# Six layers of a float32 model on one core: when PSUM banks, weight parts and norm factors are released

**Profile.** One profiled execution on the slowest core, in us unless ns is written; L12 is line 12 of the kernel. 1 busy time (PEld: TensorE's weight loads), 2 busy tenths in 40 slices (PEclk: granted clock), 3 DMA queues, 4 the chain that ended last, 5 costly groups with the idle time before them and its releaser, 6 DMA issues.

```text
span 2968.2 us, 36120 instructions
## 1 busy us (share of the span) xinstructions
PE 2844.1 (96%) x13540; PEld 2363.5 (80%) x13540; DVE 1490.6 (50%) x2015; ACT 931.0 (31%) x1291; POOL 1128.6 (38%) x461
## 2 busy tenths in 40 slices
PE   6999999999999999998999999989999989999997
PEld 5888877888787888876888878977888878788886
DVE  4544547875765544037443057647443066564412
ACT  3333424663313222234222233323222231332222
POOL 1343224102342544432444433223444434344443
PEclk9999989999999999999999999989999999999998
DMA  7564223001232333331333322212333322233332
GB/s 260 171 191 144 65 81 118 29 22 57 78 94 63 113 99 94 104 112 57 99 99 99 100 84 77 65 52 84 93 98 99 102 79 97 78 100 94 96 99 92
DMA packets 106121, 284.95 MB, mean 96 GB/s; under 512 B 38669, under 2 KB 38797, under 8 KB 104675
## 3 DMA queue, kind: packets, MB, share of 16 engines
q1 hardware_dynamic: 99360, 257.64, 28.7%
q10 hardware_dynamic: 6643, 25.64, 2.4%
HBM read 280.98 MB, written 8.85 MB: 98 GB/s over the span
## 4 chain that ended last, share of the span: by engine, by line
issue 62%; POOL 24%; PE 12%; POOLq 1%; DVE 0%; DMA 0%; ACT 0%; ACTq 0%; DVEq 0%
POOL w_lo L576 24%; PE ps L422 4%; PE ps L424 4%; PE ps L423 4%; DMA hot<-in_onehot 0%; POOLq L575 0%; POOLq L165 0%; PE ps L590 0%; DVE x L2105 0%; DVE tmp L2099 0%; PE ps L467 0%; ACT w_hi L415 0%; PE ps L462 0%; PE ps L459 0%; ACTq L1216 0%
## 5 line engine op out<-in xcount | busy, mean ns | idle before, releaser
L576 POOL TENSOR_TENSOR w_lo<-w_raw,w_hi 128x1024 fp32r<-128x1024 f32 x452 | 1127.7, 2499 | 1826.2 <-ACT w_hi L415 1826.1
L422 PE MATMUL ps<-u_hi,w_hi 128*128 128x512 f32 x2240 | 891.3, 398 | 53.6 <-DVE u_lo L1909 35.0
L423 PE MATMUL ps<-u_lo,w_hi 128*128 128x512 f32 x2240 | 882.1, 394 | 0.0
L424 PE MATMUL ps<-u_hi,w_lo 128*128 128x512 f32 x2240 | 881.8, 394 | 0.0
L415 ACT ACTIVATE w_hi<-w_raw 128x1024 fp32r<-128x1024 f32 x452 | 474.7, 1054 | 817.9 <-PE ps L424 788.3
L422 PEld LDWEIGHTS ps<-u_hi,w_hi 128*128 128x128 f32 x2240 | 427.2, 191 | 150.8 <-DVE u_lo L1909 37.6
L423 PEld LDWEIGHTS ps<-u_lo,w_hi 128*128 128x128 f32 x2240 | 427.2, 191 | 89.6 <-issue 1.9
L424 PEld LDWEIGHTS ps<-u_hi,w_lo 128*128 128x128 f32 x2240 | 426.2, 190 | 90.0
L424 PE MATMUL ps<-h_hi,w_lo 128*128 128x512 f32 x704 | 278.4, 395 | 0.0
L422 PE MATMUL ps<-h_hi,w_hi 128*128 128x512 f32 x704 | 278.4, 395 | 0.0
L423 PE MATMUL ps<-h_lo,w_hi 128*128 128x512 f32 x704 | 278.3, 395 | 0.0
(11 more groups left out here) (288 smaller groups left out, 3358.6 us busy)
## 6 DMA issues: line engine op xcount, KB each, us to landing
w_raw<-in_stream SPq DMA_DIRECT2D x452, 512.0 KB, 3.6
late_ring<-in_ada_late ACTq DMA_DIRECT2D x32, 512.0 KB, 5.2
ada_ring<-in_ada SPq DMA_DIRECT2D x8, 1024.0 KB, 7.8
dilated_bias_rows<-dilated_bias SPq DMA_DIRECT2D x18, 244.1 KB, 5.7
band_a<-dilated_bias_rows SPq DMA_DIRECT2D x96, 28.0 KB, 2.0
x<-in_x SPq DMA_DIRECT2D x8, 256.0 KB, 5.7
bias_rows<-bias_scratch ACTq DMA_DIRECT2D x4, 512.0 KB, 7.6
out_yT<-x SPq DMA_DIRECT2D x8, 256.0 KB, 2.0
```

The source lines that it names most:

```text
L422: nc.tensor.matmul(o, w[0], v[0], start=start, stop=False)
L423: nc.tensor.matmul(o, w[0], v[1], start=False, stop=False)
L424: return nc.tensor.matmul(o, w[1], v[0], start=False, stop=stop)
L576: nc.gpsimd.tensor_tensor(w_lo[:, s, :], w_raw[:, s, :], w_hi[:, s, :].bitcast(F32), ALU.subtract).then_inc(lo_ready, 1)
```

**Timings so far.**

- time, median of 3 runs (lowest to highest): 2971.45 us (2968.43 to 2975.7)
- the profiled execution: time, span: 2970.09 us, 2968.2 us
- TensorE matmuls busy: 2844.1 us, 96%
- TensorE weight loads busy: 2363.5 us, 80%
- VectorE busy: 1490.6 us, 50%
- GpSimd busy: 1128.6 us, 38%
- ScalarE busy: 931.0 us, 31%
- mean granted TensorE clock: 0.971 of full

**Reference program.**

```python
def _rms(x, g):
    y = xf * lax.rsqrt(jnp.mean(xf * xf, axis=-1, keepdims=True) + EPS)
    return (y * g).astype(x.dtype)

def _conv_mixer(xn, w_in, w_conv, w_out):
    gate_b, gate_c, hx = jnp.split(xn @ w_in, 3, axis=-1)
    u = gate_c * hx
    up = jnp.pad(u, ((0, 0), (1, 1), (0, 0)))
    conv = w_conv[0] * up[:, :-2] + w_conv[1] * up[:, 1:-1] + w_conv[2] * up[:, 2:]
    return (gate_b * conv) @ w_out

# pooling: centred window means of 2, 4, 8, 16 tokens minus x, a 256x256 product per group, a scale
# attention: p = softmax(q k + bias); a = p[:, :, 0] - lam * p[:, :, 1]; o = _rms(a v, subln_g)
# each layer: x = x + _rms(mixer(_rms(x, g[0])), g[1]); x = x + _rms(swiglu(_rms(x, g[2])), g[3])
```

**Patch.** The convolution banks get a semaphore of their own, counted at the third reading of each tile. A new `group_high_first` runs the 16 matmuls with the high weight part before it waits for the low part; it is used for the one query group of the first attention block that the first round sends through `a_project`, and for the fifth output group of the differential attention. The split of one weight chunk moves up in ScalarE's order, ahead of the bias copy. The factor behind the pooling layer is made in columns, in bank 7, like the others. In the heads, VectorE makes the previous head's outputs ahead of the second block's probabilities.

```diff
--- before.py
+++ after.py
@@ -349,6 +349,7 @@
     g_silu = sem("g_silu")
     h_done = sem("h_done")
     conv_done = sem("conv_done")
+    conv_read = sem("conv_banks_read")
     pool_in = sem("pool_in")
     pool_done = sem("pool_done")
     pad_made = sem("pad_made")
@@ -447,6 +448,17 @@
                 mm.then_inc(chunk_used, 1)
 
 
+    def group_high_first(pe, o, c, parts):
+
+        pe.wait_ge(hi_ready, c + 1)
+        for k in range(KD):
+            for j in range(2):
+                nc.tensor.matmul(o, chunk_tiles(c % RING, k)[0], parts(k)[j], start=k == 0 and j == 0, stop=False)
+        pe.wait_ge(lo_ready, c + 1)
+        for k in range(KD):
+            mm = nc.tensor.matmul(o, chunk_tiles(c % RING, k)[1], parts(k)[0], start=False, stop=k == KD - 1)
+        mm.then_inc(chunk_used, 1)
+
     def pe_sums(pe, n, src, b=7):
 
         pe.wait_ge(acc_ready, n)
@@ -457,11 +469,15 @@
         pe.wait_ge(acc_ready, n.up("acc"))
         for b in range(QB):
             pe.matmul(bank(7, 1, at=b), acc[:, b * P:(b + 1) * P], ones[:, 0:1], start=True, stop=True)
-        pe.wait_ge(y_last_sq, n.up("fin"))
+        pe.wait_ge(y_last_sq, n.up("last"))
         for b in range(QB):
             mm = pe.matmul(bank(7, 1, at=QB + b), sq[:, 1, b * P:(b + 1) * P], ones[:, 0:1], start=True, stop=True)
         mm.then_inc(y_sums, 1)
-        pe.wait_ge(y_factor, n["fin"])
+        pe_spread(pe, n)
+
+    def pe_spread(pe, n):
+
+        pe.wait_ge(y_factor, n.up("fin"))
         for b in range(QB):
             r = bass.AP(col, 12 + b, [[32, P], [0, P]])
             mm = pe.matmul(bank(6, P, at=b * P), r, ident[:, :], start=True, stop=True)
@@ -680,6 +696,9 @@
                     pe.wait_ge(s_read, 2 * UNITS * jp - 2)
                 else:
                     pe.wait_ge(bias_copied, 2)
+                    if which == 0:
+                        group_high_first(pe, bank(a_bank(jp, g, which)), BASE["a_in"] + 2 * g, u_parts)
+                        return
                 group(pe, bank(a_bank(jp, g, which)), BASE["a_in"] + A_CH * jp + 2 * g + which, 0,
                       [(0, k, u_parts(k)) for k in range(KD)])
 
@@ -979,7 +998,7 @@
                     first = is_first(it)
                     for c in range(4):
                         if not (first and c < 2):
-                            pe.wait_ge(conv_done, which * KD + 4 * it + c - 1)
+                            pe.wait_ge(conv_read, which * KD + 4 * it + c - 1)
                         for j in range(3):
                             if first and 3 * c + j < 4:
                                 continue
@@ -1025,7 +1044,10 @@
             def pool_sum(m):
 
                 pe.wait_ge(sq_ready, SQ_BEFORE_POOL + m + 1)
-                pe.matmul(bank(7), ones[:, :], sq[:, m % 2, :], start=m == 0, stop=m == KD - 1).then_inc(sq_used, 1)
+                for b in range(QB):
+                    mm = pe.matmul(bank(7, 1, at=QB * m + b), sq[:, m % 2, b * P:(b + 1) * P], ones[:, 0:1],
+                                   start=True, stop=True)
+                mm.then_inc(sq_used, 1)
 
             pe.wait_ge(win_ready, 4)
             for m in range(KD):
@@ -1202,7 +1225,10 @@
             for m in range(4, KD):
                 if m >= 6:
                     pe.wait_ge(out_evac, OUT_BEFORE_C + m - 5)
-                group(pe, bank(C_OUT_BANKS[m]), BASE["c_out"] + m, 0, [(0, k, m_parts(k)) for k in range(KD)])
+                if m == 4:
+                    group_high_first(pe, bank(C_OUT_BANKS[m]), BASE["c_out"] + m, m_parts)
+                else:
+                    group(pe, bank(C_OUT_BANKS[m]), BASE["c_out"] + m, 0, [(0, k, m_parts(k)) for k in range(KD)])
             pe_factor(pe, n)
             ffn(2)
             conv(1)
@@ -1255,6 +1281,7 @@
                 if t == 4:
                     for c in range(LATE_SLOTS):
                         act.dma_start(late_ring[:, c, :], ada_late[c]).then_inc(late_landed[c], 16)
+            split_hi(act, BASE["a_in"] + RING)
             act.wait_ge(bias_done, 2)
             nc.scalar.activation(bias_sb[0:HC, A_BIAS_AT:], ps[0:HC, 4:6, :].rearrange("p a b -> p (a b)"),
                                  ACT.Copy).then_inc(bias_copied, 1)
@@ -1270,7 +1297,8 @@
 
             def a_parts(jp, g, which):
                 at = A_CH * jp + 2 * g + which
-                chunk("a_in", at)
+                if at != 1:
+                    chunk("a_in", at)
                 act.wait_ge(chunk_used, BASE["a_in"] + at + 1)
                 b = a_bank(jp, g, which)
                 if which:
@@ -1576,8 +1604,9 @@
             for m in range(KD):
                 out_square(m)
             n.up("out", KD)
-            act.wait_ge(sq_used, n["squ"])
-            nc.scalar.activation(rs[:, :], bank(7), ACT.Sqrt, bias=eps_rms[:, 0:1], scale=1.0 / D).then_inc(dev_ready, 1)
+            act.wait_ge(y_mean, n.up("fin"))
+            nc.scalar.activation(col[:, 12:12 + QB], col[:, 12:12 + QB], ACT.Sqrt, bias=eps_rms[:, 0:1],
+                                 scale=1.0 / D).then_inc(dev_ready, 1)
             begin("up1")
             scaled_parts(1, 2)
             ffn(1, (2, 0), "c_in")
@@ -2078,21 +2107,20 @@
             layernorm(1, (0, 0, True))
 
 
-            def finish(layer, which, nxt, columns=True):
-
-                if columns:
-                    f = n.up("fin")
-                    c = col[:, 12:12 + QB]
-                    dve.wait_ge(y_sums, f)
-                    nc.vector.tensor_reduce(c, bank(7, 2 * QB).rearrange("p (j b) -> p b j", b=QB),
-                                            AX.X, ALU.add).then_inc(y_mean, 1)
-                    dve.wait_ge(dev_ready, n.up("dev"))
-                    nc.vector.reciprocal(c, c).then_inc(y_factor, 1)
-                    dve.wait_ge(y_spread, f)
-                    factor = bank(6)
+            def finish(layer, which, nxt, sets=2):
+
+                f = n.up("fin")
+                c = col[:, 12:12 + QB]
+                if sets == 2:
+                    dve.wait_ge(y_sums, n["last"])
                 else:
-                    dve_rs(dve, ch, n.up("dev"), rs[:, :])
-                    factor = rs[:, :]
+                    dve.wait_ge(sq_used, n["sq"])
+                nc.vector.tensor_reduce(c, bank(7, sets * QB).rearrange("p (j b) -> p b j", b=QB),
+                                        AX.X, ALU.add).then_inc(y_mean, 1)
+                dve.wait_ge(dev_ready, n.up("dev"))
+                nc.vector.reciprocal(c, c).then_inc(y_factor, 1)
+                dve.wait_ge(y_spread, f)
+                factor = bank(6)
 
                 def scaled_y(t):
                     g0 = norm_col(layer, which, t)
@@ -2117,7 +2145,7 @@
                     nc.vector.tensor_copy(y[:, m, :], bank(b)).then_inc(out_evac, 1)
                     add_square(acc, m, m == KD - 2)
                 else:
-                    dve.wait_ge(y_last_sq, n.get("fin", 0) + 1)
+                    dve.wait_ge(y_last_sq, n.up("last"))
                     nc.vector.tensor_copy(y[:, m, :], bank(b)).then_inc(out_evac, 1)
                     dve.wait_ge(out_evac, n["out"])
 
@@ -2161,7 +2189,9 @@
                         c1 = BASE[f"conv_in{which}"] + 3 * ci
                         for j in range(3):
                             dve.wait_ge(chunk_used, c1 + j + 1)
-                            ch(nc.vector.tensor_tensor(cv[:, j, :], bank(3 * (c % 2) + j), rs_x[:, :], ALU.mult))
+                            ins = nc.vector.tensor_tensor(cv[:, j, :], bank(3 * (c % 2) + j), rs_x[:, :], ALU.mult)
+                            ins.then_inc(conv_read, 1) if j == 2 else ch(ins)
+                        dve.wait_ge(conv_read, which * KD + ci + 1)
                         ch(nc.vector.tensor_tensor(cv[:, 1, :], cv[:, 1, :], cv[:, 2, :], ALU.mult))
                         w0 = COLS["conv_w"] + which * 24 + ci
                         ch(nc.vector.tensor_scalar(cv[:, 2, :], cv[:, 1, :], par[:, bass.ds(w0 + 8, 1)], None, ALU.mult))
@@ -2205,7 +2235,7 @@
                                                in1=inv[:, m // 2, :], op0=ALU.mult, op1=ALU.mult).then_inc(out_evac, 1)
             n.up("out", KD)
             n.up("sq", KD)
-            finish(1, 1, (1, 2, True), columns=False)
+            finish(1, 1, (1, 2, True), sets=KD)
             ffn(1, (2, 0, True))
 
 
@@ -2322,9 +2352,9 @@
                 c_maxima(hd, 1)
                 if hd:
                     c_factors(hd - 1)
+                    c_outputs(hd - 1)
                 c_probs(hd, 1)
                 if hd:
-                    c_outputs(hd - 1)
                     c_values(hd, 1)
                 c_maxima(hd, 2)
                 if more:
```

**Estimate beforehand.** TensorE, busy for 96% of the span, was taken to bound the kernel; gains of 6, 5, 3, 3 and 1.5 us at the changed places summed to 18.5 us, giving 2953 us, range 2944 to 2962.

**Effect.** The kernel needs nearly the same time, 0.34% less.

| | before | after |
|---|---|---|
| median of the runs taken together | 2970.25 us (2968.43 to 2978.31) | 2962.14 us (2956.78 to 2967.57) |
| ratio of after to before, 95% interval | | 0.9966 (0.9956 to 0.9977) |
| the profiled execution: time, span | 2970.09 us, 2968.2 us | 2956.78 us, 2954.9 us |
| mean granted TensorE clock | 0.971 | 0.972 |

The change makes the kernel 0.34% faster, about 10 us by the ratio (7 to 13).

The account below looks back on a forecast made before the run.

Parts of the forecast that it names:

- the pooling layer: Factor behind the pooling layer: square sums cost TensorE about the same, column operations replace wide reciprocal and square root, gain 1.5 us.
- The sum without any clock: All changed places together: 13 us gained if the clock gives nothing back, against 18.5 us with it.
- The early weight chunk: Third query group: low weight part ready at 68.44, matmuls start 5.8 us earlier, up to 2.5 us of clock; net 6.
- The late next chunk: Early stage: the weight chunk after the one split earlier is then late by about 1.3 us.
- The convolutions: Two 1.8 us waits end when banks are freed at the reading, plus clock behind the first: 3.6 to 7, likely 5.
- The heads and the output projection: Heads' output swap: 2 to 4.5 us, likely 3; projection's fifth group: hides 2.4 of 2.8 us, with clock 3.
- The way to slower: Delayed probabilities starve the heads' transposes and the earlier start meets late weight transfers: near 2982 us; chance of slower 0.03.

**Why the prediction was right on direction and wrong on the pooling layer.**

The forecast was 18.5 us less, 2953 us; measured were 10 us less and 2962.14 us, at the upper edge of the range, 2962. One term, the pooling layer, had the wrong sign and was 11 us off; the others together were sized too small by about 3 us. That the time still came out at the edge owes something to these errors having opposite signs, which is luck. The sum without any clock, given as 13 us, is 14 us by its own terms (5.8 less 1.3, 3.6, 2, 2.4 and 1.5).

**The main cause.** The change removes waits of TensorE and the slow clock behind them, worth about 20 us: without the pooling part it took 2951.67 us, ratio 0.9931. The pooling part alone gives about half of it back: the kernel before with only that part took 2981.79 us, ratio 1.0032, 9.5 us slower. With matmuls of one column in place of matmuls of 512 columns, TensorE's granted clock fell to 0.50 in the middle of the layer and stayed there to its end. It was not one execution's accident: over the whole kernel the granted clock was 0.967 or 0.968 in all seven executions with that part alone, against 0.969 to 0.972 in all sixteen of the kernel before.

**The step that failed.** I forecast that the pooling layer gains 1.5 us, because "the square sums cost TensorE about the same" and a reciprocal of 3.35 us gives way to a chain of about 2 us. As durations at full clock both are near: one tile's sum took 1.07 us wide and 1.00 in columns, and from the last sum's end to the next group it was 8.4 us before and 7.2 with the columns at full clock, a gain of 1.2. What I left out is that the clock is not a given. The layer's window products are narrow too (136 and 144 columns for the most part). With the wide sums between them the clock held at 1.00 through the layer; without the wide sums it fell 7.8 us into the layer in one profile and 4.6 us in the other, tiles came 3.6 us apart instead of 1.9, and the stretch took 31.0 to 33.9 us instead of 24.7. With one wide matmul put beside each set of columns, its result unused, the clock stayed full and the stretch took 29.5 us in spite of about 6 us of added work. Which of the narrow matmuls brings the first fall stays open: in the second profile only 0.7 us of one-column sums had run. I had looked for the clock only behind waits, where a removed wait gives it back, and not at what the new instructions do to it. The trace of the kernel before could have warned me: in a layer norm well ahead of it 64 matmul records of one column take 10.85 us from 406.68, and there the clock is 0.51 in the 6 us from 410, with TensorE busy for 6.00 of them.

The gains below are read as steps: how much earlier the same weight subtraction on GpSimd starts than in the kernel before, behind the changed place against ahead of it, in profiled executions.

**The early weight chunk: right at its place, not shown to last.** Forecast net 6 us; 5.1 to 5.9 us at 97 us, in the three profiles that have it. The matmuls started at 68.90 us instead of 74.25 (forecast 68.44), and the 8 us from 74 ran at clock 1.00 instead of 0.69. The late next chunk that I feared, 1.3 us, did not show as a wait: at clock 0.72 the first group itself ran until 76 us. At 742 us, ahead of the next changed place, one of the three still has all of it (6.1 us), the changed kernel has 4.6 us, and the kernel with the added wide matmuls has none (0.2 us late). Two kernels without the early part move there too, one of them by 4.2 us between 97 and 447 us, and the traces have short stretches of low clock in this stage whose number differs from one profile to the next, so this may be chance between executions; as the early part was not run by itself, neither that nor a cost of it is shown.

**The convolutions: right in kind, sized too small.** Forecast 3.6 to 7, likely 5. With only the convolution banks freed at their reading the kernel took 2964.12 us, ratio 0.9978, 6.5 us faster (4 to 9), and its profile has steps of 4.1 and 3.7 us, 7.8 together: both waits of 1.8 us and what the clock lost behind them. In the 6 us behind the first place the clock is now 1.00.

**The heads and the output projection: right in kind, sized too small.** Forecast 3 and 3 us; the steps in the kernel without the pooling part are 5.1 us (-10.0 to -15.1) and 3.9 us (-15.1 to -19.0), and 4.5 and 3.9 in the whole change. The swap removed the wait of 3.3 us outright, not 2 us of it: after it, TensorE was busy 9.94 of 10 us there at clock 1.00, where the 5 us behind the wait had run at 0.50. These two parts were not run by themselves; they are read from the traces' steps.

**The way to slower** that I named, starved transposes and late weights, near 2982 us by no working that was given, did not happen: no such wait stands in the profile after. The real risk was in the term I took for the safest.

The Trainium skill (TensorE: Matmul & The Clock Gate, "The HAM clock gate") says that the array's clock has two states, 1.2 and 2.4 GHz, and follows how busy TensorE has been. The traces agree on the two states: stretches read 0.50 or 1.00, and between them (0.58, 0.72) where the clock changed inside the stretch. The same section ties the low state to idle stretches; here it also came with TensorE's rows busy for 5.00 of 5.00 us, and the measurement decides: a busy row of the profile did not keep the clock at 1.00.

**What to carry to other kernels.**

Price a replacement of wide matmuls by narrow ones at both clock levels: equal durations at full clock say nothing if the clock falls with the new ones, and a busy share near 100% is no sign that it holds (here it fell at 5.00 of 5.00 us busy). Look first for a place in the same kernel where such narrow matmuls run already, and read the granted clock there. Where narrow work is a must, try a wide matmul beside it; here one of 448 columns beside each set of column sums kept the clock at 1.00. And count a removed wait of TensorE with the clock behind it: here waits of 1.8 us were worth 3.7 to 4.1 us each.

**What was not expected of the hardware.**

In the pooling layer the granted clock fell from 1.00 to 0.50 with no pause of TensorE longer than 0.7 us ahead of it, in a stretch of one-column matmuls and window products of mostly 136 and 144 columns, in both profiled executions that had the one-column sums without a wide matmul beside them. With the wide sums or the added wide matmuls it held through the layer's work in all the other four. The kernel before shows a fall with no pause at all: TensorE is busy without a gap from 200 us, sixteen matmul records of one column run from 202.89 to 204.84, and from 205.5 the clock is 0.50, for about 3 us; with the whole change but its pooling part the clock stays at 1.00 behind the same matmuls (198.68 us there). Useless work made the layer shorter: eight matmuls of 448 columns added about 6 us of work, and the stretch from the first window product to the next group shrank from 31.0 to 29.5 us. The kernel's median fell by some 7 us with them by the ratios (0.9942 against 0.9966), whose intervals just meet.
